# Relative bias of an attention added by VectorE from skewed copies in memory, instead of by a reversed-identity product

## What was changed

The bias rows are stored 128 times, one copy for each partition that will read them. They are read back with a step of one copy less one element, so that partition p gets the row from element 127 - p on, which is already the order of the scores. The load of the reversed identity and both products with it are gone. VectorE adds the bias to the scores, bank to SBUF, and the maxima and exponentials read the sum from there.

```diff
--- before.py
+++ after.py
@@ -109,7 +109,7 @@
         slot_in = [ctx.enter_context(nc.semaphore(f"s_slot{i}")) for i in range(NR)]
         x_in = [ctx.enter_context(nc.semaphore(f"s_xin{i}")) for i in range(TT)]
 
-        bias_rows = nc.dram_tensor("bias_rows", [H, 384], F32).ap()
+        bias_rows = nc.dram_tensor("bias_rows", [P, H, 384], F32).ap()
 
         def R(off, *dims, p0=0, p1=P):
             n = 1
@@ -174,7 +174,6 @@
         EP = A(5120, CT, NQ, C + 1)
         EN, cs = A(6160, CT, T), A(7184, CT, T)
         pads = [A(8208 + i * CT * (T + 1), CT, T + 1) for i in range(3)]
-        JJ = cst[:, C_M0T:C_M0T + P]
 
 
         id64, m0t = masks[:, 0, C:P], masks[:, 1, C:P]
@@ -503,7 +502,7 @@
                 act.activation(lt[64:128, 0, :], banks[2][64:128, 0:T], ACT.Copy).then_inc(s["lt"], 1)
                 act.activation(lt[:, 1, :], banks[2][:, T:2 * T], ACT.Sigmoid).then_inc(s["lt"], 1)
                 act.wait_ge(s["vec"], 1)
-                act.dma_start(bias_rows[:, 0:NV], R(O_B, NV, p1=H)).then_inc(s["vecst"], 16)
+                act.dma_start(bias_rows[:, :, 0:NV].rearrange("p h n -> h p n"), bcast(R(O_B, NV, p1=H), 1, P)).then_inc(s["vecst"], 16)
 
             def lora_outputs():
                 act.wait_ge(s["loraout"], 1)
@@ -517,9 +516,7 @@
                 for i in range(2):
                     act.activation(gg[:, 2 * i:2 * i + 2, :], two(1 + i), ACT.Copy).then_inc(s["gout"], 1)
                 act.wait_ge(s["xlo"], 4)
-                act.wait_ge(s["mfold"], 1)
-                act.dma_start(JJ, bias_consts[:, 768:896]).then_inc(s["hank"], 16)
-                act.dma_start(HK, bass.AP(bias_rows.tensor, 0, [[1, P], [384, H], [1, 2 * P]])).then_inc(s["hank"], 16)
+                act.dma_start(HK, bass.AP(bias_rows.tensor, P - 1, [[H * 384 - 1, P], [384, H], [1, 2 * P]])).then_inc(s["hank"], 16)
 
             def decays():
                 act.wait_ge(s["cbias"], 1)
@@ -575,7 +572,7 @@
             def exps(h):
                 act.wait_ge(s["nmx"], h + 1)
                 for q, (lo, hi) in enumerate(((0, 256), (256, 384))):
-                    act.activation(PR[:, h % 3, lo:hi], banks[6 + h % 2][:, lo:hi], ACT.Exp, bias=mx[:, h, q:q + 1],
+                    act.activation(PR[:, h % 3, lo:hi], PR[:, h % 3, lo:hi], ACT.Exp, bias=mx[:, h, q:q + 1],
                                    accum_out=rs[:, h, q:q + 1]).then_inc(s["prob"], 1)
 
             def pt_copy(h):
@@ -921,9 +918,15 @@
 
             def hmax(h):
                 dve.wait_ge(s["score"], h + 1)
-                bk_ = banks[6 + h % 2]
-                dve.reduce_max(mx[:, h, 0:1], bk_[:, 0:256], AX.X)
-                link(dve.reduce_max(mx[:, h, 1:2], bk_[:, 256:384], AX.X))
+                bk_, pr_ = banks[6 + h % 2], PR[:, h % 3]
+                if h == 0:
+                    dve.wait_ge(s["hank"], 16)
+                if h >= 3:
+                    dve.wait_ge(s["pT"], h - 2)
+                dve.tensor_tensor(pr_[:, 0:256], bk_[:, 0:256], HK[:, h, :], ALU.add)
+                link(dve.tensor_tensor(pr_[:, 256:384], bk_[:, 256:384], HK[:, h, P:2 * P], ALU.add))
+                dve.reduce_max(mx[:, h, 0:1], pr_[:, 0:256], AX.X)
+                link(dve.reduce_max(mx[:, h, 1:2], pr_[:, 256:384], AX.X))
                 dve.tensor_scalar(mx[:, h, :], mx[:, h, :], -1.0, None, ALU.mult).then_inc(s["nmx"], 1)
 
             def hnorm(h):
@@ -1455,16 +1458,13 @@
                 hp, ct = heads_of(h)
                 if h == 0:
                     pe.wait_ge(s["qkn"], 2)
-                    pe.wait_ge(s["hank"], 32)
                 if h < 2:
                     pe.wait_ge(s["tok"], 7 + h)
                 else:
                     pe.wait_ge(s["avc"], h - 1)
                 bk_ = banks[6 + h % 2]
-                pe.matmul(bk_[:, 0:256], JJ, HK[:, h, :], start=True, stop=False)
-                pe.matmul(bk_[:, 0:256], qb[hp, ct, P:T], kb[hp, ct, :], start=False, stop=True)
-                pe.matmul(bk_[:, 256:384], JJ, HK[:, h, P:2 * P], start=True, stop=False)
-                pe.matmul(bk_[:, 256:384], qb[hp, ct, 0:P], kb[hp, ct, 0:P], start=False, stop=True)\
+                pe.matmul(bk_[:, 0:256], qb[hp, ct, P:T], kb[hp, ct, :], start=True, stop=True)
+                pe.matmul(bk_[:, 256:384], qb[hp, ct, 0:P], kb[hp, ct, 0:P], start=True, stop=True)\
                   .then_inc(s["score"], 1)
 
             def turn(h):
```

## What the kernel has to compute

```python
def t5_bucket(rel):
    n = jnp.maximum(-rel, 0)
...
    return jnp.where(n < max_exact, n, large)
...
        rel = (blk * MOBA_BLOCK + offs)[None, :] - qpos[:, None]
        lo = jnp.einsum('bhqd,bhtd->bhqt', qc, k_own).astype(f32) + table_t[:, t5_bucket(rel)]
        lo = jnp.where(rel <= 0, lo, -jnp.inf)
        p = jax.nn.softmax(jnp.concatenate([ls, lo], axis=-1), axis=-1)
```

## Baseline

| what | value |
|---|---|
| time, median of 3 runs | 827.69 us (823.82 to 828.33) |
| time of the profiled execution | 826.4 us |
| its span | 824.3 us |
| TensorE busy | 619.4 us (75%) |
| VectorE busy | 255.3 us (31%) |
| ScalarE busy | 173.5 us (21%) |
| mean memory traffic | 290 GB/s |
| traffic in most of the last half of the span | 421 to 428 GB/s |
| reading the bias rows back, 1024 KB, issue to landing | 5.7 us |

### One profiled run, no edit

One profiled execution on the slowest core, in us unless ns is written; L12 is line 12 of the kernel. 1 busy time (PEld: TensorE's weight loads), 2 busy tenths in 40 slices (PEclk: granted clock), 3 DMA queues, 4 the chain that ended last, 5 costly groups with the idle time before them and its releaser, 6 DMA issues.

```text
span 824.3 us, 16038 instructions
## 1 busy us (share of the span) xinstructions
PE 619.4 (75%) x7356; PEld 476.1 (58%) x7356; DVE 255.3 (31%) x455; ACT 173.5 (21%) x292; POOL 37.8 (5%) x53
## 2 busy tenths in 40 slices
PE   1798987899989987999989656567475665664745
PEld 1787986787879887977656334344243333432423
DVE  3714865784325747243241101001010010010101
ACT  3235642533225333341100000000000000000000
POOL 4400000000000000000000000000000000000000
PEclk9999999999989999989999888978888888888887
DMA  9504522020005946669989999999999999999993
GB/s 290 190 1 159 202 103 103 2 105 2 4 2 174 423 169 206 246 272 393 421 359 427 427 423 427 421 428 422 425 426 424 426 425 423 427 423 425 427 422 112
DMA packets 38656, 238.72 MB, mean 290 GB/s; under 512 B 5468, under 2 KB 7724, under 8 KB 22204
## 3 DMA queue, kind: packets, MB, share of 16 engines
q1 hardware_dynamic: 33000, 233.62, 69.3%
q10 hardware_dynamic: 4996, 2.90, 1.2%
q0 software_dynamic: 592, 1.16, 0.5%
HBM read 236.61 MB, written 1.06 MB: 288 GB/s over the span
## 4 chain that ended last, share of the span: by engine, by line
PE 46%; DMA 34%; issue 7%; DVE 7%; ACT 5%; ACTq 1%; SPq 0%; DVEq 0%
DMA ring<-in_w_gate_dram 25%; PE bank L1327 15%; PE bank L1791 9%; DMA slab<-in_w_gate_dram 6%; PE bank L1783 3%; DMA ring<-in_w_in_dram 2%; PE bank L1817 2%; DVE wl L289 2%; ACT wh L284 1%; PE bank L1545 1%; PE bank L1560 1%; PE bank L1758 1%; PE bank L1559 1%; PE bank L1826 1%; PE bank L1354 1%
## 5 line engine op out<-in xcount | busy, mean ns | idle before, releaser
L1791 PE MATMUL bank<-ring,reg 128*32 128x256 f32 x1408 | 106.7, 470 | 86.6 <-issue 86.1
L1327 PE MATMUL bank<-xs,wh 128*128 128x256 f32 x768 | 148.7, 296 | 18.7 <-DVE wl L289 15.8
L1327 PEld LDWEIGHTS bank<-xs,wh 128*128 128x128 f32 x768 | 126.1, 201 | 22.6 <-DVE wl L289 16.9
L1791 PEld LDWEIGHTS bank<-ring,reg 128*32 128x32 f32 x1408 | 61.0, 134 | 130.6 <-issue 117.2
L1327 PE MATMUL bank<-xs,wl 128*128 128x256 f32 x384 | 111.9, 291 | 0.0
L1213 DVE TENSOR_TENSOR slab<-bank,reg 64x256 f32<-64x256 f32 x32 | 13.7, 427 | 276.9 <-ACT reg L737 276.9
L289 DVE TENSOR_TENSOR wl<-ring,wh 128x2048 fp32r<-128x2048 f32 x28 | 68.5, 2458 | 75.1 <-ACT wh L284 74.9
L1791 PE MATMUL bank<-slab,reg 128*32 128x256 f32 x640 | 53.7, 507 | 42.7 <-issue 42.7
L737 ACT ACTIVATE reg<-bank 64x256 f32<-64x256 f32 x32 | 12.0, 375 | 349.9 <-PE bank L1791 349.9
L1327 PEld LDWEIGHTS bank<-xs,wl 128*128 128x128 f32 x384 | 77.2, 201 | 0.0
L1791 PEld LDWEIGHTS bank<-slab,reg 128*32 128x32 f32 x640 | 31.3, 144 | 64.7 <-issue 59.5
(11 more groups left out here) (311 smaller groups left out, 722.9 us busy)
## 6 DMA issues: line engine op xcount, KB each, us to landing
ring<-in_w_gate_dram SPq DMA_DIRECT2D x22, 2048.0 KB, 33.9
ring<-in_w_up_dram SPq DMA_DIRECT2D x22, 2048.0 KB, 38.4
ring<-in_w_down_dram SPq DMA_DIRECT2D x22, 2048.0 KB, 39.6
ring<-in_w_in_dram SPq DMA_DIRECT2D x10, 2048.0 KB, 7.7
slab<-in_w_gate_dram SPq DMA_DIRECT2D x10, 2048.0 KB, 32.9
slab<-in_w_up_dram SPq DMA_DIRECT2D x10, 2048.0 KB, 37.4
slab<-in_w_down_dram SPq DMA_DIRECT2D x10, 2048.0 KB, 38.6
ring<-in_w_out_dram SPq DMA_DIRECT2D x2, 2048.0 KB, 9.6
```

Source lines behind the costliest of these rows:

```text
L1327: ins = pe.matmul(bank_ap, stat[a], mov[b], start=(first and i == 0 and fresh), stop=(last and i == 2), skip_group_check=True)
L1791: ins = pe.matmul(gu_bank[b][32 * j:32 * j + 32, 0:256], xt[k], w[:, k, 256 * (j % 2):256 * (j % 2) + 256], start=(k == 0), stop=(k == KD ...
```

## Forecast, written ahead of the run

The prediction took TensorE as the chain of waits, almost without a break, in the attention and delta-rule stage, with the store holding up ScalarE's sigmoids. 827.7 less 5 gained plus 12 lost gave about 834 us, range 820 to 840 us.

## Timing with the edit

The kernel now needs 0.98% more time.

The changed kernel takes 834.22 us (median of 7 runs, 832.73 to 834.61) against 825.4 us (median of 7 runs) for the kernel before on the same chip. The ratio is 1.0098, 95% interval 1.0072 to 1.0124: about 8.1 us slower by the ratio (the two medians are 8.8 us apart).

The account below looks back on a forecast made before the run.

Parts of the forecast that it names:

- both its terms: About 5 us gained on TensorE in the attention and delta-rule stage; about 12 us lost to the store of bias rows.
- its 19 us: Time from the store's issue at 55.28 us to ScalarE's sigmoids at 74.47 us, which wait for it.
- middle case: Store of bias rows at two DMA engines' worth: 29 us, between 7 us (eight engines) and 59 us (one), costing about 12 us.
- The step: Attention and delta-rule stage: dropping reversed-identity products from TensorE's chain saves 0.85 us a head, six heads, about 5 us.
- The two crowded levels: First two levels of heads, where VectorE also masks keys and splits half a weight chunk; no gain counted there.
- strongest way to the other side: Eight partitions feed eight engines, the store lands in 19 us, only TensorE's gain stays: 822.5 us; chance of faster 0.28.

## Afterwards

### Why the prediction was right in its sum and off in both its terms

The main cause of the slower time is the store of the bias rows. It grew from 12 KB to 1.57 MB, read from eight neighbouring partitions, and takes 34.9 us; ScalarE waits 15.6 us of them, ahead of weights that TensorE needs. With the store alone put into the kernel before, it took 845.84 against 826.9 us: 17.8 us slower by the ratio of the runs, 1.0215. With the additions on VectorE and without the copies, so that the bias is read in reversed order of the queries, it took 816.54 us: 10.3 us faster by its ratio, 0.9876. The two together give +7.5 us, and the change measured +8.1 us in the same way (834.22 against 825.4 us, ratio 1.0098).

**That the store would overrun its 19 us and stop the chain was right, its price too small.** The prediction had the store issued 19 us ahead of ScalarE's sigmoids (the first operations that wait for it), and took the rate of two DMA engines, 29 us, and a loss of 12 us. The store ran at 48 GB/s and took 34.9 us with its start, and the projection behind it started 15.7 us late. By the first level the lag had grown to 18.1 us (175.17 against 156.43 us, less the 0.6 us from before the store). Most of the 2.4 us between is TensorE's clock. The granted clock fell to 0.50 in the idle time and stood there until 102 us, so that the projection behind the wait took 8.25 us; before, with the clock low for a shorter part of it, it took 7.50 us. At 149 us the changed kernel met another stretch at 0.50, in which eight matmuls took 3.71 us; before they took 1.92 us at 1.00. The prediction had no term for the clock. That the store brought on the second stretch is not shown: the same eight matmuls took 3.71 us as well in the kernel with the rows spread over other partitions, where nothing waited for the store.

**Why it is so slow.** The prediction's middle case rested on eight partitions not feeding eight engines. With the rows on partitions 0, 4, ... 28 the same store of the same 1532-byte rows ran at 200 GB/s instead of 48 and the kernel took 817.04 us, so it is the place of the source in SBUF, the on-chip memory, that sets the rate. About half of the DMA engines counted as busy in both, so it was not a matter of more engines. The Trainium skill (SBUF — State Buffer, "Door 1: The DMA port swizzle") has partitions 0 to 7 on two ports and those eight on eight, each port good for 27.2 GB/s. These runs agree: 24 GB/s for each of two, 25 GB/s for each of eight.

**The gain on TensorE's chain was mis-sized.** The step was six heads times 0.85 us, about 5 us, with nothing for the two levels in which VectorE also masks keys and splits weights. The stage of the heads fell by 7.9 us, from 74.3 to 66.4 us. A head saves 1.04 us, because the second score product, with no bias product ahead of it, fell from 0.42 to 0.22 us. The two crowded levels gave 0.5 and 1.0 us (9.03 to 8.48 us and 10.02 to 9.03 us from the end of one head's scores on TensorE to the end of the next): TensorE waited for VectorE for 0.2 us in the first of them and not at all in the second, which gave as much as the levels behind it. The scores of the first head, ahead of both, gave another 1.2 us. Of the 10.3 us that the additions without the copies are faster, the stage of the heads accounts for 7.9 us. The rest is from before that stage: the first level started 3.0 us earlier than in the kernel before, and 1.5 us of these came from one projection, which took 6.01 us at full clock in place of 7.50 us. The interval of that measurement is 6.4 to 14.1 us, from its ratio, and the trace is of one execution.

**The two misses cancelled.** 12 less 5 is 7 (on 827.7 that gives 834.7, which the prediction put at about 834), and about 18 less 8 to 10 is 8 to 10; so 834 us came out of a sum in which the loss was some 6 us and the gain 3 to 5 us too small. The direction came from the mechanism that the prediction named; that the number came out within 1 us was luck. In the trace of the changed kernel the lag is 18.7 us at the first level, 10.8 us behind the heads and 8.1 us at the end; why the experts' stage gave back 2.7 us stays open.

**What the prediction did not see.** The store also slows the loads beside it: 2 MB of weights took 29.6 us to land in place of 7.7. In the changed kernel this is hidden behind ScalarE's wait for the store. With the rows moved to another region, so that ScalarE need not wait, the weights were waited for instead (8.9 us), and the kernel took 825.0 us, no faster than before. The prediction's strongest way to the other side was 822.5 us, if the store lands in its 19 us (827.7 less 5 is 822.7). That is what the store from partitions four apart shows, and the kernel took 817.04 us.

### What to carry to other kernels

A copy that repeats a few SBUF rows is priced by where those rows lie: eight neighbouring partitions gave 48 GB/s and eight partitions four apart 200 GB/s. Before taking away the wait for a slow transfer, look at what shares the DMA engines with it, as that wait may come back as another one. Work moved from the engine that sets the chain to one that waits was nearly free here, even in the two levels where the second looked full, but the data that it needs in another layout has to be paid for, and here that was about twice the gain.

### What the runs showed of the hardware

- 1024 rows of 1532 bytes from partitions 0 to 7 to memory: 48 GB/s alone, 34.9 us. From partitions 0, 4, ... 28: 200 GB/s.
- A 2 MB load beside the slow store took 29.5 to 29.6 us to land, and 7.7 us without it.
- In the changed kernel TensorE was idle from 79.4 us. Its granted clock was 1.00 at 81 to 82 us, 0.60 at 82 to 83 us and 0.50 at 83 to 84 us. It was still at 0.50 at 98 to 102 us, when TensorE was busy again, and back at 1.00 at 103 to 104 us.
- After an idle stretch of 2.5 us at the same place, the clock fell to 0.50 at 82 to 84 us in the kernel before, and stayed at 1.00 in the kernel with the additions and a single copy: the next projection took 7.50 and 6.01 us.
- About half of the DMA engines' time counted as busy both at 48 GB/s and at 200 GB/s.
- A 128-column score product (64 rows of weights) took 0.22 us in the chain behind another score product, and 0.42 us behind a product with the reversed identity.
